# A state-space scan: where its four gate projections are computed, and where the gate is multiplied on

**Trace summary.** How to read it: one execution, slowest core, us unless ns; L and a number is a source line. 1 busy time by engine, 2 the same in 40 slices (tenths; PEclk the granted TensorE clock), 3 DMA queues, 4 the chain that set the end, 5 groups by cost and what they waited for, 6 DMA issues and landing times. The chain is left out here.

```text
span 1629.9 us, 34887 instructions
## 1 busy us (share of the span) xinstructions
PE 1225.0 (75%) x14230; PEld 715.5 (44%) x14231; DVE 539.2 (33%) x1487; ACT 405.9 (25%) x932; POOL 39.0 (2%) x83
## 2 busy tenths in 40 slices
PE   4898878796899997688662898788679765655652
PEld 3355655543465554344331547544346432322321
DVE  1538555526222221111113455873511111101102
ACT  1254224412222322122112122641222211111100
POOL 0001001010000000000001000000000000000000
PEclk7999989997899999889885999989699877777776
DMA  8411988395899999999996410083899999999995
GB/s 313 127 61 40 368 322 304 113 392 244 342 412 429 428 429 429 429 429 429 429 428 227 155 50 1 2 359 133 333 417 428 429 430 429 428 429 429 429 428 206
DMA packets 84160, 515.12 MB, mean 316 GB/s; under 512 B 13917, under 2 KB 18242, under 8 KB 58746
## 3 DMA queue, kind: packets, MB, share of 16 engines
q1 hardware_dynamic: 74664, 489.60, 73.1%
q10 hardware_dynamic: 5730, 13.81, 2.2%
q0 software_dynamic: 3696, 10.73, 1.7%
HBM read 497.10 MB, written 17.01 MB: 315 GB/s over the span
## 5 line engine op out<-in xcount | busy, mean ns | idle before, releaser
L1525 PE MATMUL bank<-sb_ring,sb_scratch 128*32 128x256 f32 x3904 | 271.9, 440 | 150.3 <-DMA sb_ring<-in_moe_w_up 138.5
L1525 PEld LDWEIGHTS bank<-sb_ring,sb_scratch 128*32 128x32 f32 x3904 | 146.8, 126 | 272.9 <-issue 217.2
L1606 DVE TENSOR_TENSOR sb_scratch<-sb_scratch,bank 128x128 f32<-128x128 f32 x88 | 25.3, 288 | 702.8 <-ACT sb_scratch L1559 702.8
L1563 ACT ACTIVATE sb_scratch<-bank 32x256 f32<-32x256 f32 x352 | 131.8, 374 | 274.2 <-PE bank L1535 271.1
L1525 PE MATMUL bank<-sb_scratch 128*32 128x256 f32 x1728 | 119.4, 438 | 63.5 <-DMA sb_scratch<-in_moe_w_up 59.3
L1505 PE MATMUL bank<-sb_h,sb_scratch 128*32 128x256 f32 x2256 | 141.2, 384 | 6.1 <-DVE sb_scratch L1593 6.1
L1559 ACT ACTIVATE sb_scratch<-bank 128x128 f32<-128x128 f32 x88 | 24.4, 277 | 425.9 <-PE bank L1525 425.8
L1535 PE MATMUL bank<-sb_ring,sb_scratch 128*32 128x256 f32 x1856 | 111.5, 380 | 8.6 <-issue 8.2
L1525 PEld LDWEIGHTS bank<-sb_scratch 128*32 128x32 f32 x1728 | 62.8, 126 | 118.8 <-issue 94.9
L1505 PEld LDWEIGHTS bank<-sb_h,sb_scratch 128*32 128x32 f32 x2256 | 75.2, 111 | 54.3 <-DVE sb_scratch L1593 6.6
L1535 PEld LDWEIGHTS bank<-sb_ring,sb_scratch 128*32 128x32 f32 x1856 | 62.7, 110 | 51.2 <-issue 19.8
(11 more groups left out here) (365 smaller groups left out, 1369.4 us busy)
## 6 DMA issues: line engine op xcount, KB each, us to landing
sb_ring<-in_moe_w_gate SPq DMA_DIRECT2D x44, 2048.0 KB, 27.3
sb_ring<-in_moe_w_up SPq DMA_DIRECT2D x44, 2048.0 KB, 32.0
sb_ring<-in_moe_w_down SPq DMA_DIRECT2D x41, 2048.0 KB, 34.3
sb_ring<-in_ada_w SPq DMA_DIRECT2D x21, 2048.0 KB, 15.4
sb_scratch<-in_moe_w_gate SPq DMA_DIRECT2D x20, 2048.0 KB, 30.5
sb_scratch<-in_moe_w_up SPq DMA_DIRECT2D x20, 2048.0 KB, 34.0
sb_scratch<-in_moe_w_down SPq DMA_DIRECT2D x20, 2048.0 KB, 36.1
sorted_out<-sb_scratch ACTq DMA_DIRECT2D x88, 128.0 KB, 6.1
```

Source lines behind the costliest of these rows:

```text
L1525: last = nc.tensor.matmul(c.bank(1, 2, FQ)[MB * q:MB * q + MB, :, :], m.xt[:, k, :], m.gu[j][:, :, k, q * FQ:(q + 1) * FQ], start=k == 0, ...
L1563: last = nc.scalar.activation(m.yb[j][:, q * DQ:(q + 1) * DQ], c.ps[3][MB * q:MB * q + MB, 0:DQ], ACT.Copy)
L1606: v.tensor_tensor(m.hm, m.sg, c.ps[1][:, FQ:2 * FQ], ALU.mult).then_inc(hm_ready, 1)
```

**Old kernel.**

- median of 3 runs: 1640.15 us (1633.93 to 1640.24)
- the profiled execution's own time: 1631.72 us
- its span in the profile: 1629.9 us
- TensorE busy: 1225.0 us (75%)
- VectorE busy: 539.2 us (33%)
- ScalarE busy: 405.9 us (25%)
- HBM read: 497.10 MB

**Reference program.**

```python
def mixer_cd(h_lat, h_ctx, ...):
    q_l, k_l, v_l, z_l, xbc_l, dt_l = jnp.split(h_lat @ w_in, cuts, axis=-1)
    ...
    u = jax.nn.silu(centred_dwconv(xbc, conv_w, conv_b))      # gives xs, bm, cm
    ...
    for d in range(2):                                        # both directions of the scan
        y_c, h_c = ssd_direction(xs_c, ..., d == 1, need_ctx)
        y_l, _ = ssd_direction(xs_l, ..., h_c, d == 1, True)
    def gated_out(ys, z, n):
        y = (ys[0] + ys[1]).reshape(bsz, n, SSD_INNER)
        return rmsnorm(y * jax.nn.silu(z), norm_g)
    y_lat = concatenate([attn_l, gated_out(ys_l, z_l, n_lat)], axis=-1) @ w_out
```

**Change tried.** The four gate projections move from before the scan's loop into its first four steps, each before that step's pair product, into banks 0 and 5. ScalarE copies each out raw after the decays of that step, and takes one SiLU over all four (128x1024) after the tenth decay. VectorE multiplies the gate on after the loop, and no longer as each output block is finished. The transposes of the heads and the Gram products now stand without the projections between them.

```diff
     def bank_of(u):
         if QUERY <= u < XBC:
             return (5, 0)[u - QUERY]
+        if u >= GATE:
+            return (0, 5)[u % 2]
         return 1 + (u if u < QUERY else u - XBC) % 4
...
                 if d == 0 and j >= 2:
-                    pe.wait_ge(y_done, j - 1)
+                    pe.wait_ge(y_added, j - 1)
...
-            turn_heads(0)
-            for j in range(4):
-                copied(pe, XBC + 4 + j)
-                project(GATE + j)
-                turn_heads(j + 1)
+            for b in range(4):
+                turn_heads(b)
+            pe.wait_ge(u_ready, 8)
+            products(1)
+            turn_heads(4)
+            products(0)
             turn_heads(5)
-            pe.wait_ge(u_ready, 8)
-            copied(pe, GATE + 1)
-            products(1)
-            copied(pe, GATE + 3)
-            products(0)
...
                 for n in (2 * w + 4, 2 * w + 5):
                     if n < NS:
                         row(n)
+                if w < 4:
+                    if w == 0:
+                        pe.wait_ge(kb_ready, 1)
+                    elif w == 1:
+                        pe.wait_ge(head_copied, len(batches))
+                    else:
+                        pe.wait_ge(z_out, w - 1)
+                    project(GATE + w)
                 pair_product(w)
             pe.wait_ge(consts, 2)
+            pe.wait_ge(z_out, 4)
...
-            copy_heads(0)
-            for j in range(4):
-                act.wait_ge(product, GATE + j + 1)
-                nc.scalar.activation(m.z[:, j, :], c.ps[bank_of(GATE + j)][:, 0:SEQ], ACT.Silu).then_inc(out_a, 1)
-                copy_heads(j + 1)
-            copy_heads(5)
+            for b in range(len(batches)):
+                copy_heads(b)
             for n in range(NS):
                 decay(n)
+                if n in (1, 3, 5, 7):
+                    j = n // 2
+                    act.wait_ge(product, GATE + j + 1)
+                    nc.scalar.activation(m.z[:, j, :], c.ps[bank_of(GATE + j)][:, 0:SEQ], ACT.Copy).then_inc(z_out, 1)
+                if n == 9:
+                    act.wait_ge(z_out, 4)
+                    nc.scalar.activation(m.z, m.z, ACT.Silu).then_inc(z_ready, 1)
...
             def finish(j):
                 dve.wait_ge(y_part, 2 * j + 2)
-                step(v.scalar_tensor_tensor(m.y[:, j, :], m.u[:, j, 0:SEQ], ..., ALU.mult, ALU.add))
-                dve.wait_ge(out_a, 8 + j + 1)
+                v.scalar_tensor_tensor(m.y[:, j, :], m.u[:, j, 0:SEQ], ..., ALU.mult, ALU.add).then_inc(y_added, 1)
+            def times_gate(j):
+                dve.wait_ge(z_ready, 1)
+                dve.wait_ge(y_added, j + 1)
                 v.tensor_tensor(m.y[:, j, :], m.y[:, j, :], m.z[:, j, :], ALU.mult).then_inc(y_done, 1)
...
                 if w in (3, 5, 7):
                     finish((w - 3) // 2)
+            for j in range(3):
+                times_gate(j)
             finish(3)
+            times_gate(3)
```

More of the change, by code:

```diff
@@ L1858, in project_ssd_stage @@
     NS = 2 * SH
+    kb_ready, z_out, z_ready, y_added = S("key_sums_ready"), S("gate_copied"), S("gate_ready"), S("pair_added")
     mean_r, root_r, head_ready, head_turned, head_copied, q_out = (
@@ L2189, in _ @@
             step(v.tensor_tensor(m.kb[:, LT:, :], acc[:, LT:, :], m.a[:, LT:, :], ALU.subtract))
+            dve.sem_inc(kb_ready, 1)
             dve.wait_ge(xs_copied, NT)
@@ L2216, in finish @@
                 dve.wait_ge(y_part, 2 * j + 2)
-                step(v.scalar_tensor_tensor(m.y[:, j, :], m.u[:, j, 0:SEQ], m.d_col[:, j:j + 1], c.bank(6 + j % 2, 2, SEQ)[:, j // 2, :],
-                                            ALU.mult, ALU.add))
-                dve.wait_ge(out_a, 8 + j + 1)
+                v.scalar_tensor_tensor(m.y[:, j, :], m.u[:, j, 0:SEQ], m.d_col[:, j:j + 1], c.bank(6 + j % 2, 2, SEQ)[:, j // 2, :],
+                                       ALU.mult, ALU.add).then_inc(y_added, 1)
+            def times_gate(j):
+                dve.wait_ge(z_ready, 1)
+                dve.wait_ge(y_added, j + 1)
                 v.tensor_tensor(m.y[:, j, :], m.y[:, j, :], m.z[:, j, :], ALU.mult).then_inc(y_done, 1)
```

**Predicted.** The prediction took the stage to bound the kernel microsecond for microsecond: 17 for longer loop steps + 3.7 for the SiLU - 2 of slack - 9 before the loop, about 10 us slower, so 1650 us, range 1643 to 1657.

**Outcome.** The edit cost 0.91% of the run time.

| | before | after |
|---|---|---|
| median of 4 runs each | 1639.35 us (1633.93 to 1640.24) | 1654.59 us (1651.25 to 1655.9) |
| ratio | | 1.0091, 95% interval 1.0066 to 1.0117 |
| the profiled execution's own time | 1631.72 us | 1653.78 us |
| its span | 1629.9 us | 1652.0 us |

The kernel became slower by 0.9%, about 15 us.

A forecast was written before the change was run, and what follows sets the result against it.

The forecast's parts named there:

- the transposes and products ahead of the loop would run slowly: Before the loop: a thinly used TensorE may run the heads' transposes and the Gram products slowly, limiting the time saved.
- the loop would begin 7 to 10 us earlier: Before the loop: without four projections of 3.6 us ahead of the Gram products, it starts earlier; 9 us was used.
- its sum: Whole kernel: 17 for the steps, plus 3.7 for the SiLU, minus 2 of slack, minus 9 before the loop.
- a step would take 7.8 us: In the loop: decays 2.7, a row about 1.0, projection 3.6, copy about 0.5; four steps at 4.2 more, 17 us.
- the engines take turns: In the loop: ScalarE waits for gate projection w, which TensorE starts only after row 2w+5, itself waiting for decay 2w+1.
- the SiLU with two table loads would cost 3.7 us: In the loop, on ScalarE: two table loads of 1.3 us and about 1.1 of the SiLU's own, 3.7 us.
- ScalarE's slack would take back 2: In the loop's last steps: ScalarE's slack takes back some 2 us.
- the way to a time not slower: Rival: projections mostly fill TensorE's gaps, the loop grows some 10 us, the start gives 10 back, 1641 us; within 0.5%: 0.33.
- every microsecond of the stage as one of the kernel: Whole stage: later experts' weight requests and the attention wait for its end, so its change counts fully in the kernel's time.
- 10 were forecast: Stage and kernel: the terms together make it about 10 us slower.
- the 1650: Whole kernel: the predicted time in us, range 1643 to 1657; slower by over 0.5% had chance 0.64.

**Why the prediction was right on the time, and where its steps were off.**

The main cause of the measured loss is that the four gate projections stand in a loop in which TensorE was full already: a step of two decays grew from 3.58 to 7.64 us, and the stretch from the loop's first row to the request for the output projection's weights from 42.9 to 58.5 us, while only 7.0 us were saved ahead of the loop. The stage, counted from the last SiLU of the convolution's channels to that request, lost 8.6 us, the same within 0.15 in two traces of each kernel. With the projections left ahead of the loop, and only the late SiLU and the late gate kept of the change, it lost nothing.

- The prediction said that the transposes and products ahead of the loop would run slowly and the loop would begin 7 to 10 us earlier, and put 9 in its sum. It was 7.0: TensorE ran there at a granted clock of 0.65, and the first eight matmuls of the Gram products took 3.62 us, the time of 16 in a projection. The mechanism was right, and the size taken from it 2 us too large. Against that, the loop's first 24 matmuls took 5.66 us and not 8.26, a gain that the sum did not have.
- It said that a step would take 7.8 us, because the engines take turns: decays, row, projection, copy. The step took 7.64, and the trace shows this order, with the next row 0.16 us behind a decay. But the turns are not what made the step long. With the copies taken one step later, so that no decay stood behind a projection, a step still took 7.04 us, and TensorE was busy for all of it. The turns are 0.6 of the 4.1 us that a step grew by. In all, the later copies gave back 4.2 of the 15.6 us, and the SiLU moved behind the last decay another 2.2; 9.2 stay. The four projections are 14.2 us of work for TensorE. The first of them was absorbed: from the loop's first row to its first pair product it is 9.04 us with it, and 9.50 before without it. Each of the other three lengthened its step by 3.5 us (7.04 against 3.58). The prediction counted what ScalarE does in a step, 2.7 of 3.6 us, and never asked for TensorE's share: the windows view of the kernel before has it busy for 9.77 of 10 us in the loop.
- It said that the SiLU with two table loads would cost 3.7 us and that ScalarE's slack would take back 2. The SiLU took 3.66 us on ScalarE. Moved behind the last decay, with the copies already later, it gave back 2.2 us, of which 0.9 is a faster TensorE in the last two pair products, which a second trace of the unchanged kernel ran slowly as well. In the kernel of before, with the projections where they were, the same SiLU and the late gate cost nothing, and the stage even became 0.6 us shorter: what the SiLU costs depends on what else holds the loop up.
- It named as the way to a time not slower that the projections fill gaps of TensorE and hold no decay back, with the loop 10 us longer and the start 10 shorter. With the copies later and the SiLU last, TensorE had no gaps left: the stretch was 9.2 us longer, but the start gave 7.1, and the stage was still 2.1 us longer than before.
- It took every microsecond of the stage as one of the kernel. The stage lost 8.6 us where 10 were forecast, but the kernel lost 13 to 15 (ratios 1.0086 and 1.0091). That the stage came so near to the 10 is in part luck: the start gave 2.0 us less than the sum had, and the loop grew by 15.6 us where the sum had 18.7. The stage alone would have taken the time from 1639 to 1648 us; the 5 to 7 us beyond it were not forecast and took it past the 1650.

What these 5 to 7 us are, the runs show only in part. The attention behind the stage took 59.0 us in both traces of the changed kernel, and 50.5, 59.4 and 50.5 us in three traces of kernels with the order of before (means of 59.0 and 53.5, 5.5 us apart, which with 8.6 makes 14.1). But that sum rests on so few traces that it is no explanation: the trace with 59.4 us is of an execution of 1640.42 us, close to the median of before, and against it the changed kernel's attention lost nothing, while its stage began 3 to 4 us later. Where the attention differs, the granted clock differs, as in this windows view of the changed kernel's attention (the clock is the third number from the end):

```profile
1071.00:1078.00 7.00, 6.99 (x8) 2.48 (x8) 4.13 (x13) 3.18 (x7) 0.00 (x0) 0.50 0.85 305
...
1083.00:1088.00 5.00, 5.00 (x23) 2.87 (x23) 3.44 (x11) 2.21 (x6) 0.00 (x0) 0.50 1.03 437
1088.00:1093.00 5.00, 5.00 (x15) 2.13 (x12) 2.90 (x11) 0.58 (x3) 0.00 (x0) 0.50 0.99 423
1093.00:1098.00 5.00, 5.00 (x26) 3.19 (x25) 2.76 (x10) 2.78 (x8) 0.00 (x0) 0.60 1.02 428
...
1108.00:1113.00 5.00, 5.00 (x27) 2.90 (x25) 2.87 (x11) 1.45 (x4) 0.00 (x0) 0.73 0.01 5
```

It was 0.50, the 1.2 GHz level, to 1093 us, 22 us into the attention, and 0.60 to 0.87 for the next 35 us; in the first trace of before it was 0.50 for 17 us and 0.97 or more from then on. In both cases TensorE had been idle for 5.1 us ahead of it. The Trainium skill (TensorE: Matmul & The Clock Gate, Part 1: The HAM clock gate) says that the number of matmuls that run at the slow level varies between runs of one kernel, with the phase of the activity monitor at the kernel's start. The traces show a variation of that kind in the middle of a kernel, where one unchanged program took 50.5 and 59.4 us for the same attention; whether the phase is its reason, no run shows. Whether a changed stage makes the longer stretch at the half clock more frequent, or two and three traces only happened to fall so, is open. The kernel with the projections left ahead of the loop and the SiLU and gate late, whose stage was 0.6 us shorter, also took 3.8 us more than before (ratio 1.0023) and had 58.1 us of attention, which speaks for the first but does not show it.

**What to carry to other kernels.**

Before work is moved into a loop to fill gaps, read the busy time of the engine that will do it in a window inside of that loop, and not over the stage: at 9.77 of 10 us there is nothing to fill, and three of the four projections came back in nearly full length, 3.5 us a step. Put a copy that waits for another engine as late in its stream as its buffer allows, since everything behind it waits too. And where a kernel changes by half a per cent, compare the stretch that was changed (here the same within 0.1 us in every repeat), because stages that were not touched differ by 9 us between two executions. Even then look inside of it: in one repeat two differences of 1.2 us in TensorE's pace cancelled.

**What was not expected of the hardware.**

- The attention of one unchanged program took 50.5 us in one execution and 59.4 in another, with the granted clock at 0.50 for 17 us in the first, and 0.97 or more from then on, and for 32 us in the second, and 0.66 to 0.85 from then on. That is 0.5% of the kernel, as much as the change cost in its own stage.
- The table loads took 1.28 us each, and the SiLU began 0.01 us after the load ended (1047.52 + 1.28, and 1048.81). The Trainium skill (ScalarE: Activation LUTs, What ACT_TABLE_LOAD costs) adds a drain of about 1.38 us to each switch. This case does not show it: the load itself started 0.01 us after the decay's end, and the two switches and the SiLU together took 3.66 us, the sum of 1.28, 1.06 and 1.28 within 0.04.
